# A decoder step on one core: the feed-forward's tokens split 300/220, with one 440-column matmul over the high and low activations of the 220

## The chip, the cores and the metric

The kernel runs on one core of one Trainium2 chip. The metric is device time in microseconds of one execution; the figure of a kernel is the median of its timed runs. The five engines of the core are named as in the profile: PE (TensorE, with its weight loads as PEld), DVE (VectorE), ACT (ScalarE), POOL (GpSimd) and SP (SyncE, which here issues the weight transfers).

## The reference

One layer of a decoder with two groups of heads side by side (a gated convolution and windowed attention), over 528 prompt positions (16 learned ones, 512 tokens) and 8 sample tokens, in float32, model width 2048. The change concerns the feed-forward at its end:

```
D_FF = ((8 * D_MODEL + 767) // 768) * 256          # 5632

def swiglu(hn, w_gate, w_up, w_down):
    return (jax.nn.silu(hn @ w_gate) * (hn @ w_up)) @ w_down

hp = hp + merge_groups(bg, cy, ao, conv_norm_g[l], attn_norm_g[l], w_out[l])
hp = hp + swiglu(rms_norm(hp, norm2_g[l]), w_gate[l], w_up[l], w_down[l])
```

The 16 learned positions drop out after attention, so the feed-forward has 512 + 8 = 520 tokens.

## The kernel before

**High and low parts.** Matmuls run in float32r, a rounded float32. To keep float32 accuracy each operand is split: ACT writes the rounded high part (`w_hi`, line 779), DVE subtracts it from the raw value to get the low part (`w_lo`, line 1013). A product is three matmul passes that add up in PSUM: high weights with high activations, high weights with low activations, low weights with high activations. Activations live as `a_hi` and `a_lo` (16 blocks of 128 model rows by 536 tokens, the 520 of the feed-forward from column 16 on) and, inside the feed-forward, as `f_hi` and `f_lo` (4 blocks by 520 tokens).

**Units.** A unit is a weight slab of 128 output columns over the whole width: 16 blocks k of 128x128 weights in one of two slots. `unit` (line 379 on) does for each k the three passes, and each pass twice, over two halves of the tokens (h = 0, 1): 260 columns each in the feed-forward, into the two PSUM banks of `pu[slot]`. That is six matmuls a weight block, and each loads its 128x128 weights anew. Line 406 is the matmul of all units.

**Feed-forward.** The 44 slabs of 128 inner columns go in 11 chunks c of four (f = 0 to 3). For each f PE does a gate unit in slot 0 and an up unit in slot 1. DVE multiplies the gate's banks by the norm (line 1297), ACT applies Silu (973), POOL multiplies by the norm (1525), DVE multiplies the up unit's banks by that (1303), ACT rounds the product into `f_hi` (976), DVE writes `f_lo` (1305). Behind each of its two products DVE also makes the low part of the next weights of that slot. After four f the chunk goes through the down projection: 16 output tiles of 128 (d, o), each 4 blocks k by three passes by two halves, line 687, into one of four pairs of banks (`pair[q]`, two in `pu`, two in `pa`). The first two tiles are begun with k = 0 to 2 (`down_start`), since the last block waits for the `f_lo` of f = 3. DVE adds each tile to the residual `res` (line 1318). In the last chunk only the two pairs in `pu` are used, and each finished tile is transposed by PE (738, 739) between the tiles, then scaled by DVE.

**Order.** Each engine's program is written out by hand and runs in that order. Banks are handed back by counters `free0` to `free3`, which DVE raises after it read a pair; finished units by `unit_done` and `down_done`; weights by `hi_made` and `lo_made`. SP loads the raw weights of a half slab when `lo_made` says that the old ones are used.

## Time and profile before

| | us |
|---|---|
| median of the timed runs (3 runs, 2253.7 to 2258.81) | 2255.86 |
| span of the profiled execution | 2252.2 |
| PE busy / PEld busy | 2217.3 / 2189.5 |
| DVE busy | 930.2 |
| ACT busy | 591.9 |
| POOL busy | 362.8 |

The span is that of one profiled execution, from its first to its last instruction; the timed runs also hold what lies around it. Times in rows are counted from the span's start. "Busy" of PE means that at least one matmul is under way; matmuls overlap, so that a duration of one is longer than the distance to the next, and it is the distance that adds up. L406 is line 406 of the kernel. A group such as `pu<-a_hi,w_hi 128*128 128x260` is a matmul with 128x128 weights that streams 260 columns.

### The profile page before, as it was taken

The page shows a single profiled execution, that of the slowest core. Times are in us where ns is not written, and L with a number is a line of the kernel's source. Part 1 is how long each engine was busy: PE and PEld are TensorE (multiplying, and loading weights), DVE is VectorE, ACT ScalarE, POOL GpSimd, SP SyncE. Part 2 cuts the span into 40 slices and gives each one's busy share as a digit, 9 for nine tenths or more (in the row PEclk, how much of TensorE's full clock was granted, in tenths as well). Part 3 has the DMA queues.
Part 4 walks back from the last instruction along what each step waited for, and adds up shares of the span by engine and source line. Part 5 has one row for each costly group of instructions (what it writes and reads, how often), then busy time and mean ns, then how long its engine had stood idle before and what let it go on. Part 6 is the DMA issues. An engine that isn't in the chain of part 4 may idle for free.

```text
span 2252.2 us, 43181 instructions
## 1 busy us (share of the span) xinstructions
PE 2217.3 (98%) x18357; PEld 2189.5 (97%) x18357; DVE 930.2 (41%) x1099; ACT 591.9 (26%) x780; POOL 362.8 (16%) x310
## 2 busy tenths in 40 slices
PE   7999999999999999999999999999999999999997
PEld 6999999999998999999999999999999999999997
DVE  6743444547446343333433334333343333334335
ACT  4232323243113212212122222222212222221221
POOL 6121212425665000000000000000000000000024
PEclk9999999999999999999999999999999999999998
DMA  8422222322343323233332323223233232332222
GB/s 246 151 69 84 75 84 82 114 81 82 112 114 104 96 94 91 93 94 93 93 93 93 91 90 94 80 96 89 93 93 93 93 93 93 89 91 94 83 91 77
DMA packets 325754, 217.43 MB, mean 97 GB/s; under 512 B 7294, under 2 KB 296678, under 8 KB 325496
## 3 DMA queue, kind: packets, MB, share of 16 engines
q1 hardware_dynamic: 318496, 201.61, 29.9%
q0 software_dynamic: 2048, 8.21, 1.2%
q10 hardware_dynamic: 5160, 6.88, 0.9%
q8 instruction: 39, 0.64, 0.1%
q14 instruction: 11, 0.09, 0.0%
HBM read 207.80 MB, written 10.95 MB: 97 GB/s over the span
## 4 chain that ended last, share of the span: by engine, by line
PE 96%; DVE 2%; POOL 0%; ACT 0%; DMA 0%; issue 0%; ACTq 0%; DVEq 0%; POOLq 0%
PE pu L406 66%; PE pu L687 12%; PE pa L687 10%; PE pa L406 4%; DVE a_lo L1127 1%; PE pa L509 1%; PE pu L529 1%; PE pu L439 1%; PE pa L518 1%; PE pa L738 0%; DVE w_lo L1020 0%; DVE a_hi L1029 0%; DMA cvs<-conv_w 0%; DVE w_lo L1013 0%; DVE a_lo L1032 0%; PE pa L424 0%
## 5 line engine op out<-in xcount | busy, mean ns | idle before, releaser
L406 PE MATMUL pu<-a_hi,w_hi 128*128 128x260 f32 (+2 forms) x4160 | 840.3, 283 | 0.8 <-ACT cvs L824 0.5
L406 PE MATMUL pu<-a_lo,w_hi 128*128 128x260 f32 (+2 forms) x4160 | 839.2, 283 | 0.0
L406 PE MATMUL pu<-a_hi,w_lo 128*128 128x260 f32 (+2 forms) x4160 | 835.9, 282 | 0.0
L406 PEld LDWEIGHTS pu<-a_hi,w_hi 128*128 128x128 f32 x4160 | 640.3, 189 | 13.3 <-issue 11.7
L406 PEld LDWEIGHTS pu<-a_hi,w_lo 128*128 128x128 f32 x4160 | 643.3, 189 | 0.0
L406 PEld LDWEIGHTS pu<-a_lo,w_hi 128*128 128x128 f32 x4160 | 639.3, 188 | 0.0
L1013 DVE TENSOR_TENSOR w_lo<-w_raw,w_hi 128x1024 fp32r<-128x1024 f32 x364 | 464.8, 1317 | 186.8 <-ACT w_hi L779 181.3
L779 ACT ACTIVATE w_hi<-w_raw 128x1024 fp32r<-128x1024 f32 x364 | 364.3, 1048 | 671.6 <-PE pa L687 365.9
L1525 POOL TENSOR_TENSOR xs<-xs,rstd 128x520 f32<-128x520 f32 x44 | 57.9, 1317 | 1389.8 <-ACT xs L973 1389.8
L687 PE MATMUL pu<-f_hi,w_hi 128*128 128x260 f32 x768 | 155.8, 284 | 0.0
L687 PE MATMUL pu<-f_hi,w_lo 128*128 128x260 f32 x768 | 154.7, 283 | 0.0
L687 PE MATMUL pu<-f_lo,w_hi 128*128 128x260 f32 x768 | 154.0, 282 | 0.0
L1297 DVE TENSOR_TENSOR xs<-pu,rstd 128x520 f32<-128x520 f32 x44 | 30.8, 699 | 297.9 <-PE pu L406 297.4
L1303 DVE TENSOR_TENSOR xs<-pu,xs 128x520 f32<-128x520 f32 x44 | 30.8, 700 | 282.5 <-PE pu L406 282.5
L976 ACT ACTIVATE f_hi<-xs 128x520 f32 x44 | 28.1, 640 | 395.0 <-DVE xs L1303 395.0
L687 PE MATMUL pa<-f_hi,w_lo 128*128 128x260 f32 x640 | 129.0, 283 | 0.0
L687 PE MATMUL pa<-f_hi,w_hi 128*128 128x260 f32 x640 | 128.9, 283 | 0.0
L687 PE MATMUL pa<-f_lo,w_hi 128*128 128x260 f32 x640 | 128.2, 281 | 0.0
L1318 DVE TENSOR_TENSOR res<-pa,res 128x520 f32<-128x520 f32 x80 | 56.0, 700 | 173.9 <-PE pa L687 173.9
L687 PEld LDWEIGHTS pu<-f_hi,w_hi 128*128 128x128 f32 x768 | 118.3, 188 | 0.3
L973 ACT ACTIVATE xs<-xs 128x520 f32<-128x520 f32 x44 | 28.1, 638 | 343.7 <-DVE xs L1297 343.7
L687 PEld LDWEIGHTS pu<-f_lo,w_hi 128*128 128x128 f32 x768 | 118.0, 188 | 0.0
(206 smaller groups left out, 1803.0 us busy)
## 6 DMA issues: line engine op xcount, KB each, us to landing
w_raw<-w_gate SPq DMA_DIRECT2D x88, 512.0 KB, 4.6
w_raw<-w_up SPq DMA_DIRECT2D x88, 512.0 KB, 4.4
w_raw<-w_down SPq DMA_DIRECT2D x88, 512.0 KB, 4.0
w_raw<-w_in SPq DMA_DIRECT2D x72, 512.0 KB, 4.9
w_raw<-w_out SPq DMA_DIRECT2D x32, 512.0 KB, 3.9
q_s<-x_t POOLq DMA_DIRECT2D x16, 260.0 KB, 3.7
y_prompt<-y_nat SPq DMA_DIRECT2D x8, 512.0 KB
res<-x_prompt SPq DMA_DIRECT2D x4, 768.0 KB, 7.4
```

What stands on the lines that cost most here:

```text
L406: last = mm(outs[h], wt[:, slot, w], a[:, k, col0 + h * n:col0 + h * n + n], start=start and i == 0, stop=stop and i == 2)
L439: last = mm(pu[slot][:, h, 0:W_KV], wt[:, slot, k * P:k * P + P], a[:, k, h * W_KV:h * W_KV + W_KV], start=k == 0 and i == 0, stop=k == KT ...
L509: last = mm(s_ps[:, 2 * pr + hh, :], q_s[r, hh, P * i:P * i + P], k_g[r, P * i:P * i + 256], start=hh == 0, stop=True, skip_group_check=True)
L687: last = mm(pair[q][:, h, 0:W_OUT], wt[:, slot, 512 * k + P * o:512 * k + P * o + P], a[:, k, h * W_OUT:h * W_OUT + W_OUT], start=k == 0 a ...
L779: act.activation(w_hi[:, slot, part], w_raw[:, slot, part], ACT.Copy).then_inc(s.hi_made, 1)
L973: act.activation(t_a, t_c, ACT.Silu).then_inc(s.silu_made, 1)
L976: act.activation(f_hi[:, bass.ds(f, 1), :].rearrange("p a n -> p (a n)"), t_c, ACT.Copy).then_inc(s.f_hi_made, 1)
L1013: dve.tensor_tensor(w_lo[:, slot, part], w_raw[:, slot, part], w_hi[:, slot, part].bitcast(F32), ALU.subtract).then_inc(s.lo_made, 1)
L1297: dve.tensor_tensor(halves(t_c), pu[0][:, :, 0:W_OUT], halves(rstd[:, 0:OUT]), ALU.mult).then_inc(free[0], 1)
L1303: dve.tensor_tensor(halves(t_c), pu[1][:, :, 0:W_OUT], halves(t_a), ALU.mult).then_inc(free[1], 1)
L1318: dve.tensor_tensor(r, pair[q][:, :, 0:W_OUT], r, ALU.add).then_inc(free[q], 1)
L1525: pool.tensor_tensor(t_a, t_a, rstd[:, 0:OUT], ALU.mult).then_inc(s.silu_scaled, 1)
```

## The change

Of the 520 tokens of the feed-forward the first 300 are now the head and the last 220 the tail. `a_hi`, `a_lo` become one tensor `a_hl` with the high and the low part behind each other, and `f_hi`, `f_lo` one tensor `f_hl`. For each weight block a new helper, `head_tail`, issues five matmuls: high weights over the high head (300 columns, bank 0), high weights over the high and the low tail in one matmul of 2 x 220 = 440 columns (bank 1, columns 0 to 219 and 220 to 439), high weights over the low head (300), low weights over the high head (300), low weights over the high tail (220, onto columns 0 to 219 of bank 1). The sum of the tail's two halves is left to DVE: its product becomes one over the head, one over the 440 columns into a scratch (`t_hl`), a wait on its own counter and an addition of 220 (`scaled_sum`); the addition into `res` becomes three steps with a wait. ACT waits for the new counter `tail_summed` in place of the bank counters. Units outside the feed-forward keep `unit`.

```diff
+HEADT, TAILT = 300, 220
...
-            a_hi = sb(c1, "a_hi", [P, KT, TOK], F32R)
-            a_lo = sb(c1, "a_lo", [P, KT, TOK], F32R)
+            a_hl = sb(c1, "a_hl", [P, 2, KT, TOK], F32R)
+            a_hi, a_lo = a_hl[:, 0], a_hl[:, 1]
...
+        t_hl = cy[:, 0:2 * TAILT].rearrange("p (a n) -> p a n", a=2)
...
+            def head_tail(banks, w_h, w_l, hl, col0, start, stop):
+
+                head, tail = slice(col0, col0 + HEADT), slice(col0 + HEADT, col0 + HEADT + TAILT)
+                both = banks[:, 1, 0:2 * TAILT].rearrange("p (a n) -> p a n", a=2)
+                mm(banks[:, 0, 0:HEADT], w_h, hl[:, 0, head], start=start, stop=False)
+                mm(both, w_h, hl[:, :, tail], start=start, stop=False)
+                mm(banks[:, 0, 0:HEADT], w_h, hl[:, 1, head], start=False, stop=False)
+                mm(banks[:, 0, 0:HEADT], w_l, hl[:, 0, head], start=False, stop=stop)
+                return mm(banks[:, 1, 0:TAILT], w_l, hl[:, 0, tail], start=False, stop=stop)
...
+                    last = head_tail(pu[slot], w_hi[:, slot, w], w_lo[:, slot, w], a_hl[:, :, k, :], N_META,
+                                 k == 0, k == KT - 1)
...
-                unit(m, 1, N_META, W_OUT)
+                ffn_unit(m, 1)
...
-                    for i, (wt, a) in enumerate([(w_hi, f_hi), (w_hi, f_lo), (w_lo, f_hi)]):
-                        for h in range(2):
-                            last = mm(pair[q][:, h, 0:W_OUT], wt[:, slot, 512 * k + P * o:512 * k + P * o + P],
-                                      a[:, k, h * W_OUT:h * W_OUT + W_OUT],
-                                      start=k == 0 and i == 0, stop=k == FT - 1 and i == 2)
+                    w = slice(512 * k + P * o, 512 * k + P * o + P)
+                    last = head_tail(pair[q], w_hi[:, slot, w], w_lo[:, slot, w], f_hl[:, :, k, :], 0,
+                                 k == 0, k == FT - 1)
...
-                act.wait_ge(s.free0, 8 * c + f + 27)
+                act.wait_ge(s.tail_summed, 2 * (4 * c + f) + 1)
...
+            def scaled_sum(banks, by, bank_free, count):
+
+                dve.tensor_tensor(t_c[:, 0:HEADT], banks[:, 0, 0:HEADT], by[:, 0:HEADT], ALU.mult)
+                dve.tensor_tensor(t_hl, banks[:, 1, 0:2 * TAILT].rearrange("p (a n) -> p a n", a=2),
+                                  by[:, HEADT:OUT].unsqueeze(1).to_broadcast([P, 2, TAILT]),
+                                  ALU.mult).then_inc(bank_free, 1)
+                dve.wait_ge(bank_free, count)
+                dve.tensor_tensor(t_c[:, HEADT:OUT], t_hl[:, 0, :], t_hl[:, 1, :], ALU.add).then_inc(s.tail_summed, 1)
...
-                dve.tensor_tensor(halves(t_c), pu[0][:, :, 0:W_OUT], halves(rstd[:, 0:OUT]),
-                                  ALU.mult).then_inc(free[0], 1)
+                scaled_sum(pu[0], rstd, free[0], 8 * c + f + 27)
...
-                r = halves(res[:, 4 * d + o, :])
-                dve.tensor_tensor(r, pair[q][:, :, 0:W_OUT], r, ALU.add).then_inc(free[q], 1)
+                r = res[:, 4 * d + o, :]
+                dve.tensor_tensor(r[:, HEADT:OUT], pair[q][:, 1, 0:TAILT], r[:, HEADT:OUT],
+                                  ALU.add).then_inc(s.tail_added, 1)
+                dve.tensor_tensor(r[:, 0:HEADT], pair[q][:, 0, 0:HEADT], r[:, 0:HEADT], ALU.add)
+                dve.wait_ge(s.tail_added, 16 * c + 4 * d + o + 1)
+                dve.tensor_tensor(r[:, HEADT:OUT], pair[q][:, 1, TAILT:2 * TAILT], r[:, HEADT:OUT],
+                                  ALU.add).then_inc(free[q], 1)
```

On PE, the end of an up unit and the first tile of the down projection, before (names are those of the memory: `pu<-a_hi,w_hi` writes `pu` from activations `a_hi` and weights `w_hi`; what the instruction waits for stands in brackets):

```order
L406 MATMUL pu<-a_hi,w_lo 128x260 x2
L722 REGISTER_ALU
L722 COMPARE_AND_BRANCH
L705 ISA
L700 ISA [waits lo_made]
L684 ISA [waits free0]
L687 MATMUL pu<-f_hi,w_hi 128x260 [waits f_lo_made]
L687 MATMUL pu<-f_hi,w_hi 128x260
L687 MATMUL pu<-f_lo,w_hi 128x260 x2
L687 MATMUL pu<-f_hi,w_lo 128x260 x2
```

The same place in the changed kernel:

```order
L395 MATMUL pu<-a_hl,w_lo 128x220
L750 REGISTER_ALU
L750 COMPARE_AND_BRANCH
L733 ISA
L728 ISA [waits lo_made]
L714 ISA [waits free0]
L391 MATMUL pu<-f_hl,w_hi 128x300 [waits f_lo_made]
L392 MATMUL pu<-f_hl,w_hi 128x440
L393 MATMUL pu<-f_hl,w_hi 128x300
L394 MATMUL pu<-f_hl,w_lo 128x300
L395 MATMUL pu<-f_hl,w_lo 128x220
```

The waits stand where they stood; of six matmuls of one width there are five of three widths, and the last one of a block is the shortest.

On DVE, one f of the feed-forward up to the low part of the product, before (`xs` holds `t_c` and `t_a`):

```order
L1297 TENSOR_TENSOR xs<-pu,rstd 128x520 [waits unit_done]
L1012 ISA
L1013 TENSOR_TENSOR w_lo<-w_raw,w_hi 128x1024 [waits hi_made]
L1012 REGISTER_ALU
L1013 TENSOR_TENSOR w_lo<-w_raw,w_hi 128x1024 [waits hi_made]
L1301 ISA
L1302 REGISTER_ALU [waits silu_scaled]
L1303 TENSOR_TENSOR xs<-pu,xs 128x520 [waits unit_done]
L1305 ISA [waits f_hi_made]
L1305 TENSOR_TENSOR f_lo<-xs,f_hi 128x520
```

The part from the up unit's product to the first addition in the changed kernel (`cvs` holds the scratch `t_hl`):

```order
L1324 TENSOR_TENSOR xs<-pu,xs 128x300 [waits unit_done]
L1325 TENSOR_TENSOR cvs<-pu,xs 128x440
L1329 TENSOR_TENSOR xs<-cvs 128x220 [waits free1]
L1341 ISA [waits f_hi_made]
L1341 TENSOR_TENSOR f_hl<-xs,f_hl 128x520
L1040 REGISTER_ALU
L1041 TENSOR_TENSOR w_lo<-w_raw,w_hi 128x1024 [waits hi_made]
L1040 REGISTER_ALU
L1041 TENSOR_TENSOR w_lo<-w_raw,w_hi 128x1024 [waits hi_made]
```

Each product of 520 columns is now 300, 440 and 220, the last behind DVE's own counter; the low part and the weight splits follow as before.

## Rows read from the trace of the kernel before

**Rows 1.** Page, parts 1 and 4: busy us (share) and instructions; chain shares.

```profile
PE 2217.3 (98%) x18357; PEld 2189.5 (97%) x18357; DVE 930.2 (41%) x1099; ACT 591.9 (26%) x780; POOL 362.8 (16%) x310
...
PE 96%; DVE 2%; POOL 0%; ACT 0%; DMA 0%; issue 0%; ACTq 0%; DVEq 0%; POOLq 0%
```

**Rows 2.** Chain that ended last, one chunk: start us, us, what.

```profile
1126.38 91.42 PE pu L406 x768
1217.80 5.76 PE pu L687 x48
1223.56 5.75 PE pa L687 x48
```

**Rows 3.** Busy time by stretch: gate and up, down; PEclk is the granted clock.

```profile
core 0: us, PE busy (x) PEld busy (x) DVE busy (x) ACT busy (x) POOL busy (x), PEclk, DMA share, GB/s
1126.40:1217.80 91.40, 91.40 (x770) 91.40 (x770) 27.64 (x27) 24.91 (x27) 5.27 (x4) 1.00 0.30 92
1217.80:1263.80 46.00, 46.00 (x386) 46.00 (x386) 21.07 (x25) 8.57 (x9) 0.00 (x0) 1.00 0.30 91
529.50:531.50 2.00, 2.00 (x11) 1.41 (x9) 2.00 (x4) 0.69 (x1) 0.55 (x1) 1.00 0.16 43
```

**Rows 4.** PE at 530 us: timeline (start, us), then line 634's durations (ns min/median/max).

```profile
530.46 1.04 PE L634 MATMUL pa<-acc_a,ones 128*128 128x260 f32 x4
...
L634 PE MATMUL pa<-acc_a,ones x4: 382/382/383, 530.5 to 531.1; 128*128 128x260 f32 x4
```

**Rows 5.** Timeline of PEld, weight loads of matmuls with eight columns.

```profile
505.18 2.98 PEld L583 LDWEIGHTS pa<-xs,kv 128*128 128x128 f32 x26
```

**Rows 6.** Line 583: durations ns min/median/max, first and last start.

```profile
L583 PEld LDWEIGHTS pa<-xs,kv x32: 188/192/302, 504.8 to 508.3; 128*128 128x128 f32 x32
L583 PE MATMUL pa<-xs,kv x32: 173/256/363, 505.0 to 508.3; 128*128 128x8 f32 x32
```

**Rows 7.** Timeline of PE, the end of a run of matmuls.

```profile
140.24 0.28 PE L406 MATMUL pu<-a_lo,w_hi 128*128 128x260 f32 x1
140.48 0.28 PE L406 MATMUL pu<-a_hi,w_lo 128*128 128x260 f32 x1
```

**Rows 8.** Timeline of PEld, the same place.

```profile
140.25 0.31 PEld L406 LDWEIGHTS pu<-a_hi,w_lo 128*128 128x128 f32 x2
140.69 0.64 PEld L529 LDWEIGHTS pu<-p_pt,v_g 128*64 128x64 f32 x8
```

**Rows 9.** Line 687: durations ns min/median/max, first and last start.

```profile
L687 PE MATMUL pu<-f_hi,w_hi x768: 277/283/368, 805.4 to 2233.2; 128*128 128x260 f32 x192
L687 PE MATMUL pu<-f_lo,w_hi x768: 278/282/289, 805.7 to 2233.4; 128*128 128x260 f32 x192
```

**Rows 10.** Chain that ended last, matmuls with 268 columns.

```profile
60.37 5.92 PE pu L406 x48
```

**Rows 11.** DVE by line from 850 us on: xcount | busy us, mean ns | idle before.

```profile
L1318 DVE TENSOR_TENSOR res<-pa,res 128x520 f32<-128x520 f32 x73 | 51.1, 700 | 158.7 <-PE pa L687 158.7
L1303 DVE TENSOR_TENSOR xs<-pu,xs 128x520 f32<-128x520 f32 x40 | 28.0, 700 | 257.8 <-PE pu L406 257.8
L1297 DVE TENSOR_TENSOR xs<-pu,rstd 128x520 f32<-128x520 f32 x40 | 28.0, 699 | 277.6 <-PE pu L406 277.6
L1345 DVE TENSOR_TENSOR y_s<-pa,g_fin 8x128 f32<-8x128 f32 x16 | 4.3, 269 | 0.0
```

**Rows 12.** Timeline of DVE ahead of down.

```profile
1217.84 0.70 DVE L1303 TENSOR_TENSOR xs<-pu,xs 128x520 f32<-128x520 f32 x1 [6.45 <-PE pu L406]
1219.47 0.70 DVE L1305 TENSOR_TENSOR f_lo<-xs,f_hi 128x520 f32 x1 [0.93 <-ACT f_hi L976]
1220.29 2.36 DVE L1013 TENSOR_TENSOR w_lo<-w_raw,w_hi 128x1024 fp32r<-128x1024 f32 x2
```

**Rows 13.** Timeline of ACT ahead of down.

```profile
1218.67 0.64 ACT L976 ACTIVATE f_hi<-xs 128x520 f32 x1 [9.00 <-DVE xs L1303]
```

**Rows 14.** Chain that ended last, last chunk.

```profile
2184.82 0.71 DVE res L1318
...
2189.21 0.44 PE pa L738 x4
...
2199.47 0.54 PE pa L738 x4
...
2213.24 0.54 PE pa L738 x4
...
2233.97 0.71 DVE res L1318
```

More of the change, by code:

```diff
@@ L184, in __init__ @@
         self.res_made = sem("res_made")
+        self.tail_summed = sem("tail_summed")
+        self.tail_added = sem("tail_added")
         self.silu_made = sem("silu_made")
@@ L244, in build @@
             sst = sb(c1, "sst", [P, 6])
-            a_hi = sb(c1, "a_hi", [P, KT, TOK], F32R)
-            a_lo = sb(c1, "a_lo", [P, KT, TOK], F32R)
+            a_hl = sb(c1, "a_hl", [P, 2, KT, TOK], F32R)
+            a_hi, a_lo = a_hl[:, 0], a_hl[:, 1]
         SHARED = (16 * KCOL + 16 * P) + PC + 5 * HEAD + 2 * TOK + 512 + 2048 + P + CT * 18
         with ExitStack() as c2:
-            f_hi = sb(c2, "f_hi", [P, FT, OUT], F32R)
-            f_lo = sb(c2, "f_lo", [P, FT, OUT], F32R)
+            f_hl = sb(c2, "f_hl", [P, 2, FT, OUT], F32R)
+            f_hi, f_lo = f_hl[:, 0], f_hl[:, 1]
             g_fin = sb(c2, "g_fin", [P, D_MODEL])
@@ L381, in _, with ffn_unit @@
             mm = nc.tensor.matmul
+            def head_tail(banks, w_h, w_l, hl, col0, start, stop):
[6 more added lines that the diff above has]
+                return mm(banks[:, 1, 0:TAILT], w_l, hl[:, 0, tail], start=False, stop=stop)
+            def ffn_unit(m, slot, inserts=None, ready=None):
+                for k in range(KT):
+                    if inserts and k in inserts:
+                        inserts[k]()
+                    if k == 0:
+                        pe.wait_ge(s.lo_made, 4 * m + 2 * slot + 1)
+                    if k == 8:
+                        pe.wait_ge(s.lo_made, 4 * m + 2 * slot + 2)
+                    if ready:
+                        pe.wait_ge(s.a_lo_made, ready + k)
+                    w = slice(k * P, k * P + P)
+                    last = head_tail(pu[slot], w_hi[:, slot, w], w_lo[:, slot, w], a_hl[:, :, k, :], N_META,
+                                 k == 0, k == KT - 1)
+                last.then_inc(s.unit_done, 1)
             def unit(m, slot, col0, n, inserts=None, ready=None, order=None, tell=False, split=False):
@@ L672, in gate_up @@
                 pe.wait_ge(s.free0, 8 * c + f + 26)
-                unit(m, 0, N_META, W_OUT, {12: norm_ffn} if first else None, ready=33 if first else None)
+                ffn_unit(m, 0, {12: norm_ffn} if first else None, ready=33 if first else None)
                 pe.wait_ge(s.free1, 8 * c + f + 26)
@@ L971, in gate_up @@
                 m = 6 * c + f + U_P3 // 2
-                act.wait_ge(s.free0, 8 * c + f + 27)
+                act.wait_ge(s.tail_summed, 2 * (4 * c + f) + 1)
                 act.activation(t_a, t_c, ACT.Silu).then_inc(s.silu_made, 1)
                 weights(m + 1, 0)
-                act.wait_ge(s.free1, 8 * c + f + 27)
+                act.wait_ge(s.tail_summed, 2 * (4 * c + f) + 2)
                 act.activation(f_hi[:, bass.ds(f, 1), :].rearrange("p a n -> p (a n)"), t_c,
@@ L1302, in gate_up @@
                 dve.wait_ge(s.unit_done, 2 * m + 2)
-                dve.tensor_tensor(halves(t_c), pu[1][:, :, 0:W_OUT], halves(t_a), ALU.mult).then_inc(free[1], 1)
+                scaled_sum(pu[1], t_a, free[1], 8 * c + f + 27)
                 dve.wait_ge(s.f_hi_made, 4 * c + f + 1)
```

## The prediction

> **What bounds the kernel now.** I read the busy times first, then the chain that ended last, then single instructions of the feed-forward. TensorE is busy 98% of the span and holds 96% of the chain; no other engine is above 41% [rows 1]. From 722 us on the chain is TensorE alone: eight gate and up units (768 matmuls) take 91.42 us and a tile group of the down projection 5.76 or 5.75 us for 48 [rows 2]. That is 91.42/768 = 119.0 ns for a 260-column matmul in gate and up, and (5.76+5.75)/96 = 119.9 ns in down, at a granted clock of 1.00, the 2.4 GHz level [rows 3]. Streaming 260 columns at 2.4 GHz is 108.3 ns, so 10.7 and 11.6 ns a matmul are something else. What that something is decides the change, since the columns of a weight block are 6 x 260 = 1560 before and 300+440+300+300+220 = 1560 after.
>
> Four readings bear on it. At the same clock, fp32 matmuls of 260 columns come every (1.04-0.382)/3 = 219 ns [rows 4]: two passes of 108.3 ns and only 2.6 ns more, although each loads its own weights too. Eight-column matmuls, with nothing to stream, come every (2.98-0.192)/25 = 111.5 ns (one load lasts 192) [rows 5, 6]: that is the floor that loading 128x128 weights sets. A 260-column matmul that has no load beside it (the next load begins at 140.69) lasts 0.28 us, like those with one [rows 7, 8]. And equal matmuls scatter from 277 to 289 ns (368 is one after a wait) [rows 9]. So I read the extra as small stalls inside the full-rate stream, not as a price per weight load and not as a wait for weights. (The ends of matmuls are modelled, so this rests more on spacings than on durations.) In the fp32r stretch with 268 columns the spacing is 5.92/48 = 123.3 ns [rows 10], 4.3 more for 8 columns: what it streams more is 3.3, so neither a fixed extra nor one per column is excluded by it.
>
> **The change, part by part.** There are 44 x 2 x 16 = 1408 weight blocks in gate and up and 11 x 16 x 4 = 704 in down, 2112 in all.
>
> *The matmuls.* With stalls in proportion to columns, gate and up lose (119.0-108.3-2.6)/260 = 0.0312 ns a column and down (119.9-108.3-2.6)/260 = 0.0345. A 300-column matmul then takes 125.0+2.6+9.4 = 137.0 ns (down 138.0), the 440-column one 183.3+2.6+13.7 = 199.7 (down 201.1). The 220-column one would stream in 91.7+2.6+6.9 = 101 ns, but the weights of the next block load beside it, and the floor is 111.5. A block in gate and up takes 3 x 137.0+199.7+111.5 = 722.0 against 6 x 119.0 = 714.2, 7.8 ns more; in down 726.5 against 719.4, 7.1 more. 1408 x 7.8 = 11.0 us and 704 x 7.1 = 5.0 us: +16.0 us. The bounds: if the extra is a fixed 10.7 (11.6) ns a matmul, a block is 712.7 (716.1), and the sum is -2.2-2.3 = -4.4 us; if nothing but 2.6 ns is left, it is -75.5 us (worked out below). I take the value per column because the rows at half the rate, with just as many matmuls and loads, have next to no extra.
>
> The floor is the term that speaks against this split. The Trainium skill ("TensorE: Matmul & The Clock Gate", LDWEIGHTS) gives a load as its columns over 1.2, so 107 ns for 128, longer than the 91.7 ns stream of 220 columns; the 111.5 ns of the trace agrees. With 107 in place of 111.5 the sum would be 2112 x 4.5 = 9.5 us lower.
>
> *DVE on gate and up.* One product over 520 columns, 699 or 700 ns, becomes 300, then 440, then an addition of 220. Between 128 columns (269 ns, on 8 partitions) and 520 (699) a column costs 1.10 ns [rows 11], which gives 458+611+370 = 1.44 us, and I add 0.1 for the wait on its own semaphore, a row that the trace lacks (0 to 0.2): +0.85 us before Silu or the high copy may begin. This is covered. Ahead of down it is tightest: the product begins at 1217.84 and the low part is written at 1219.47+0.70 = 1220.17, after the copy on ACT [rows 12, 13]. TensorE needs it after six block-tiles that begin at 1217.80 [rows 2], 36 x 0.1199 = 4.3 us, at 1222.1. 1.9 us of slack become about 1.0. The DVE queue behind it (two weight splits of 1.2 us, to 1222.65) has until the second group, 11.5 us after the first. POOL's scaling of the gate and SP's weight loads keep their places.
>
> *DVE on down.* An addition of 700 ns becomes 370+458+370 = 1.20 us and a wait, +0.55. Through the loop a bank is wanted again three tiles later (8.6 us), so it costs nothing there. In the last chunk, where two banks alternate, TensorE does wait for additions: at 2184.82 and at 2233.97 the chain runs through one [rows 14], +0.55 each. After a weight split the queue of DVE is late, and transposes that take 0.44 us elsewhere take 0.54 at 2199.47 and 2213.24: 0.1 of wait that grows by about 0.45 twice. Together +2.0 us.
>
> The sum is +18.0 us on the profiled execution's 2252.2. The three timed runs have their median 3.7 us above that span, which lies around it and does not change: 2255.9+18 = 2274 us.
>
> **The rivals.**
> *A fixed start price.* If the extra belongs to each matmul, five pay it in place of six, and the floor on the short one takes most of it back: -4.4+2.0 = -2.4, 2253.5 us. For it: the widths in the trace are too close to tell, as said. Against it: half-rate matmuls start as often without it. Chance 0.25; its own range, with the floor at a load's best, is 2238 to 2262.
>
> *The extra vanishes.* Stream (110.9 with 2.6) and load floor (111.5) are nearly equal at 260 columns; if the 119 come from that tie, longer streams are free of it: 3 x 127.6+185.9+111.5 = 680 a block, -34.0 x 1408 - 39.2 x 704 = -75.5 us, with the tail 2182. Against it: 268 columns cost more, not the same, and the stream without a load beside it is no shorter. Chance 0.10. The skill's page on TensorE (Back-to-back issue gap) has columns over 2.4 plus 2.5 ns for a warm matmul, which is this rival's price; the 119.0 ns of the trace does not agree with it at 260.
>
> *Five matmuls that act as six.* The 440 columns are two runs of 220 that lie a whole activation array apart. If the stream starts anew at the second run, it pays the start again: 10.7 ns x 2112 = 22.6 us on the fixed price, 2276; 2.6 ns, 5.5 us, on the forecast, 2279. No instruction of before reads in two such runs. Chance 0.10.
>
> *A short matmul at half rate.* No fp32r matmul under 260 columns is in the trace; if 220 go at the fp32 rate, 185.9 replaces 111.5: +74.4 x 2112 = +157 us, 2431. Chance 0.03.
>
> *A wait ahead of down.* If DVE's three steps take over 1.0 us more than I have them, TensorE waits at each of the 11 chunks; one us each is +11, 2285. Chance 0.07.
>
> **How the numbers follow.** The forecast has 0.45 and its own range 2262 to 2286. The range leaves out the two far cases (0.13) and the outer edges: 2238, the low end of the fixed price, to 2298, forecast, second start and waits together. About 0.2% (4.5 us) is what a measurement here can tell from no change: faster lies under 2251.4, slower over 2260.4. Faster: 0.10 and half of the fixed price, with a little from the forecast's lower edge, 0.25. Same: the other part of the fixed price and the lower edge, 0.17. Slower: 0.58.
>
> **What would show it.** In the profile after: the spacing from a 440-column matmul to its successor (199.7; 194 with a fixed price; 186 if the extra vanishes), from a 300-column one (137; 135.7; 127.6) and from the 220-column one (111.5; 101 if loads are hidden after all). Eight units should take about 128 x 722 = 92.4 us against 91.42. TensorE should still hold the chain, without idle time ahead of down. I am wrong if the long matmul costs clearly less per column than the 260 does.

## The result, and the profile after

The changed kernel takes 2284.89 us in the median of 4 runs (2283.66 to 2285.92), the kernel before 2255.2 beside it. The ratio is 1.0131 with a 95% interval of 1.0117 to 1.0145: slower by 1.3%, on the side forecast, 11 us above the forecast time and 1.1 us inside the upper end of the range. Medians and ratios in this text leave out two executions far from all others, one of 4392.08 us of the kernel before and one of 3030.13 us of the kernel with a stride of 2152 bytes.

The page of the changed kernel, busy times and chain shares, answers to [rows 1]:

```profile
PE 2246.1 (98%) x16245; PEld 2189.5 (96%) x16245; DVE 1057.0 (46%) x1627; ACT 592.0 (26%) x780; POOL 364.0 (16%) x310
...
PE 95%; DVE 3%; POOL 0%; ACT 0%; DMA 0%; issue 0%; ACTq 0%; DVEq 0%; POOLq 0%
```

2112 matmuls are gone, TensorE still holds the chain, and it is busy 28.8 us longer. The weight loads, one fewer a block, have the same busy time to a tenth: in the feed-forward of the kernel before a load was always under way; now there is idle time between them.

Busy time of one chunk, its eight gate and up units and then its down projection, answers to [rows 3]:

```profile
core 0: us, PE busy (x) PEld busy (x) DVE busy (x) ACT busy (x) POOL busy (x), PEclk, DMA share, GB/s
1135.14:1228.88 93.75, 93.75 (x642) 91.91 (x641) 32.76 (x43) 24.90 (x27) 5.24 (x4) 1.00 0.30 89
1228.88:1275.21 46.32, 46.32 (x322) 45.53 (x321) 26.94 (x57) 8.57 (x9) 0.00 (x0) 1.00 0.30 91
```

The clock is the same 1.00. Unrounded, gate and up take 93.746 us against 91.419 (a block 732.4 ns against 714.2) and down 46.321 against 45.987 (723.8 against 718.6). Over 11 chunks that is 25.6 + 3.7 = 29.3 us of the 31.3 by which the span grew (2283.5 against 2252.2). So the time came inside TensorE's own stream, seven eighths of it in gate and up. Of the other 2.0 us, 0.9 lie ahead of the feed-forward, whose first matmul starts at 722.4 us against 721.5 (the units there have the same matmuls, and in the later runs with the same places of the tiles or the 96-byte shift it starts anywhere from 721.8 to 723.1), and 1.1 come from the start of the last down projection on, beyond what its matmuls take longer.

One block of gate and up, matmuls and loads of the changed kernel in order of start (start, us):

```profile
1150.12 0.30 PE L393 MATMUL pu<-a_hl,w_hi 128*128 128x300 f32 x1
1150.12 0.19 PEld L394 LDWEIGHTS pu<-a_hl,w_lo 128*128 128x128 f32 x1
1150.26 0.30 PE L394 MATMUL pu<-a_hl,w_lo 128*128 128x300 f32 x1
1150.26 0.19 PEld L395 LDWEIGHTS pu<-a_hl,w_lo 128*128 128x128 f32 x1
1150.39 0.26 PE L395 MATMUL pu<-a_hl,w_lo 128*128 128x220 f32 x1
1150.39 0.19 PEld L391 LDWEIGHTS pu<-a_hl,w_hi 128*128 128x128 f32 x1
1150.49 0.31 PE L391 MATMUL pu<-a_hl,w_hi 128*128 128x300 f32 x1
1150.50 0.19 PEld L392 LDWEIGHTS pu<-a_hl,w_hi 128*128 128x128 f32 x1
1150.64 0.36 PE L392 MATMUL pu<-a_hl,w_hi 128*128 128x440 f32 x1
```

The load beside a matmul brings the weights of the next one, and normally starts with the matmul (2.5 to 3.2 ns behind it in the mean). Behind the 220-column matmul (line 395) the next one starts after only 0.10 us, but the load beside that one comes a hundredth later (10.4 ns in the mean), 0.11 after the load ahead, and that 300 (line 391) then lasts 0.01 longer and takes 0.15 us to the next, where the other 300s take 0.13 to 0.14. Means over the blocks of the second to the eleventh chunk: 101.3 ns behind the 220, 149.1 behind the 300 that follows, 203.4 behind the 440, 138.5 and 140.1 behind the other two 300s. In down (first to tenth chunk) they are 101.2, 148.5, 199.9, 136.3 and 137.8. So there is a floor that loading weights sets, 108.5 to 109.0 ns from one load to the next here, and it is booked on the next matmul.

DVE by line, from 850 us on (xcount | busy us, mean ns | idle before), answers to [rows 11]:

```profile
L1356 DVE TENSOR_TENSOR res<-pu,res 128x300 f32<-128x300 f32 x89 | 40.9, 460 | 0.0
...
L1354 DVE TENSOR_TENSOR res<-pu,res 128x220 f32<-128x220 f32 x88 | 33.6, 382 | 51.7 <-PE pu L395 51.7
L1358 DVE TENSOR_TENSOR res<-pu,res 128x220 f32<-128x220 f32 x89 | 33.5, 377 | 0.0
...
L1329 DVE TENSOR_TENSOR xs<-cvs 128x220 f32<-128x220 f32 x80 | 31.1, 388 | 2.8
...
L1325 DVE TENSOR_TENSOR cvs<-pu,xs 128x440 f32<-128x440 f32 x40 | 24.2, 606 | 0.0
L1324 DVE TENSOR_TENSOR xs<-pu,rstd 128x300 f32<-128x300 f32 x40 | 18.8, 470 | 268.2 <-PE pu L395 268.2
```

DVE ahead of down, whose first matmul starts at 1228.88, answers to [rows 12]:

```profile
1229.09 0.47 DVE L1324 TENSOR_TENSOR xs<-pu,xs 128x300 f32<-128x300 f32 x1 [6.03 <-PE pu L395]
1229.47 0.61 DVE L1325 TENSOR_TENSOR cvs<-pu,xs 128x440 f32<-128x440 f32 x1
1230.12 0.39 DVE L1329 TENSOR_TENSOR xs<-cvs 128x220 f32<-128x220 f32 x1
1231.46 0.70 DVE L1341 TENSOR_TENSOR f_hl<-xs,f_hl 128x520 f32 x1 [0.96 <-ACT f_hl L1004]
```

The low part is there at 1232.16; TensorE wants it six blocks after 1228.88, 6 x 0.724 = 4.34 us later, at 1233.2. The slack is 1.1 us, and PE has no idle time there.

The end of the chain in the last chunk (start, us), answers to [rows 14]:

```profile
2264.53 0.39 DVE res L1354
2264.92 0.38 DVE res L1356
2265.30 0.31 DVE res L1358
2265.65 0.66 PE pa L766 x4
```

The additions on the chain take 1.1 us where the one of before took 0.71.

### The profile page after: what moved, and what is told of

Read it like the earlier page. It is cut to its first block, busy times and chain, and to the rows that moved or that the text cites. A ratio compares the mean times of both kernels' runs of the same rounds, so it can differ in the third digit from the quotient of the medians.

```text
span 2283.5 us, 39733 instructions
## 1 busy us (share of the span) xinstructions
PE 2246.1 (98%) x16245; PEld 2189.5 (96%) x16245; DVE 1057.0 (46%) x1627; ACT 592.0 (26%) x780; POOL 364.0 (16%) x310
## 4 chain that ended last, share of the span: by engine, by line
PE 95%; DVE 3%; POOL 0%; ACT 0%; DMA 0%; issue 0%; ACTq 0%; DVEq 0%; POOLq 0%
PE pu L436 21%; PE pu L392 16%; PE pu L391 12%; PE pu L393 11%; PE pu L394 11%; PE pu L395 8%; PE pa L436 4%; PE pa L392 3%; PE pa L391 2%; PE pa L394 2%; PE pa L393 2%; PE pa L395 1%; DVE a_hl L1155 1%; DVE a_hl L1057 1%; PE pa L539 1%; PE pu L559 1%
## 5 line engine op out<-in xcount | busy, mean ns | idle before, releaser
L392 PE MATMUL pu<-a_hl,w_hi 128*128 128x440 f32 x1408 | 514.5, 365 | 0.0
L436 PE MATMUL pu<-a_hl,w_hi 128*128 128x260 f32 (+2 forms) x2688 | 440.2, 286 | 0.7 <-ACT cvs L852 0.5
L391 PE MATMUL pu<-a_hl,w_hi 128*128 128x300 f32 x1408 | 440.0, 313 | 0.0
L394 PE MATMUL pu<-a_hl,w_lo 128*128 128x300 f32 x1408 | 426.0, 303 | 0.0
L393 PE MATMUL pu<-a_hl,w_hi 128*128 128x300 f32 x1408 | 425.1, 302 | 0.0
L436 PEld LDWEIGHTS pu<-a_hl,w_hi 128*128 128x128 f32 x2688 | 369.7, 189 | 13.0 <-issue 11.7
L395 PE MATMUL pu<-a_hl,w_lo 128*128 128x220 f32 x1408 | 372.4, 264 | 0.0
L394 PEld LDWEIGHTS pu<-a_hl,w_lo 128*128 128x128 f32 x1408 | 265.5, 189 | 20.0
L436 PE MATMUL pu<-a_hl,w_lo 128*128 128x260 f32 (+2 forms) x1344 | 271.7, 284 | 0.0
L392 PEld LDWEIGHTS pu<-a_hl,w_hi 128*128 128x128 f32 x1408 | 269.7, 192 | 0.1
L393 PEld LDWEIGHTS pu<-a_hl,w_hi 128*128 128x128 f32 x1408 | 266.6, 189 | 0.0
L395 PEld LDWEIGHTS pu<-a_hl,w_lo 128*128 128x128 f32 x1408 | 266.0, 189 | 0.0
L391 PEld LDWEIGHTS pu<-a_hl,w_hi 128*128 128x128 f32 x1408 | 265.9, 189 | 0.1
L436 PEld LDWEIGHTS pu<-a_hl,w_lo 128*128 128x128 f32 x1344 | 208.7, 189 | 0.0
L392 PE MATMUL pu<-f_hl,w_hi 128*128 128x440 f32 x384 | 139.0, 362 | 0.0
L1004 ACT ACTIVATE f_hl<-xs 128x520 f32 x44 | 28.1, 640 | 407.7 <-DVE xs L1329 407.7
```

The source lines that it names most:

```text
L391: mm(banks[:, 0, 0:HEADT], w_h, hl[:, 0, head], start=start, stop=False)
L392: mm(both, w_h, hl[:, :, tail], start=start, stop=False)
L393: mm(banks[:, 0, 0:HEADT], w_h, hl[:, 1, head], start=False, stop=False)
L394: mm(banks[:, 0, 0:HEADT], w_l, hl[:, 0, head], start=False, stop=stop)
L395: return mm(banks[:, 1, 0:TAILT], w_l, hl[:, 0, tail], start=False, stop=stop)
L436: last = mm(outs[h], wt[:, slot, w], a[:, k, col0 + h * n:col0 + h * n + n], start=start and i == 0, stop=stop and i == 2)
```

## The experiments

Theory at the start: the forecast's own (stalls in proportion to columns, and the load floor under the 220). Rivals: a second start in the two-run 440, and DVE. Tables by stretch have the columns of the one above; where there are two lines for a kernel, the first is gate and up and the second down.

**Two runs or one.** The 440 columns come as neighbours of the high part, in place of two runs.

```diff
-                both = banks[:, 1, 0:2 * TAILT].rearrange("p (a n) -> p a n", a=2)
...
-                mm(both, w_h, hl[:, :, tail], start=start, stop=False)
+                mm(banks[:, 1, 0:2 * TAILT], w_h, hl[:, 0, col0:col0 + 2 * TAILT], start=start, stop=False)
```

> Asks whether the 440 columns cost a second start because they lie in two runs. The 440-column matmul reads 440 neighbouring columns of the high part instead (so the low part of the last 220 tokens is left out of the product); all else as in the change. In the changed kernel its successor starts 203.4 ns later in gate and up and 199.9 ns in down. Theory (stalls in proportion to columns, and the load floor under the 220): the spacing stays within 3 ns of these, time 2279 to 2291 us. Rival (each run pays a start of 10.7 ns): 193 and 189 ns, 2112 x 10.7 = 22.6 us less than the change, about 2262 us.

Measured: 2282.78 us, ratio 1.0119 (1.0103 to 1.0134).

```profile
1135.24:1228.46 93.22, 93.22 (x642) 91.61 (x641) 32.75 (x43) 24.90 (x27) 5.24 (x4) 1.00 0.30 90
1228.46:1275.06 46.60, 46.60 (x322) 45.77 (x321) 26.92 (x57) 8.57 (x9) 0.00 (x0) 1.00 0.31 90
```

The 440 takes 200.0 ns in gate and up (203.4 in two runs) and 202.7 in down (199.9). One goes down by 3.4 ns, a little more than the 3 allowed for, the other up by 2.8: the second run does not pay a start of 10.7 ns. Whether it pays one or two ns can't be told here, since its 440 columns also lie in other places of SBUF, and places turn out below to move times by as much.

**No matmul under the floor.** HEADT, TAILT = 264, 256: widths 264, 512, 264, 264 and 256, the computation complete.

```diff
-HEADT, TAILT = 300, 220
+HEADT, TAILT = 264, 256
```

> Head of 264 and tail of 256, nothing else changed: the short matmul has 256 columns, 106.7 ns of stream, and with stalls it lasts longer than the load floor of 111.5. Theory: the floor no longer binds, so a block is 650 + 5 x 2.6 + 1560 x (0.031 to 0.040) = 711 to 725 ns in gate and up (732.4 in the change, 714.2 before) and 711 to 717 in down (723.8 and 718.6); 2249 to 2272 us, most likely 2259. The first matmul of a block starts without the wait of some 10 ns that it has now. Rival (a fixed start per matmul, the floor unimportant): the block hardly moves from the change, 727 to 732 ns, 2275 to 2285 us.

Measured: 2251.35 us (11 runs), ratio 0.9981 (0.9971 to 0.9990). This is faster than both kernels.

```profile
1126.73:1218.12 91.39, 91.39 (x642) 85.92 (x641) 33.39 (x43) 24.92 (x27) 5.31 (x4) 1.00 0.30 92
1218.12:1263.69 45.57, 45.57 (x322) 42.70 (x321) 27.56 (x57) 8.56 (x9) 0.00 (x0) 1.00 0.31 92
```

A block takes 714.0 ns in gate and up, like the six matmuls, and 712.0 in down, 6.6 less: 11 x 0.416 = 4.6 us, nearly all that the chunks gain; the medians differ by 4.0. PEld now has 5.5 us of idle time in 91.4, where the change has 1.8, and no load is late: each starts 2.5 to 3.3 ns behind its matmul in the mean, behind the 256 too. The 512 takes 230.8 and 232.7 ns, 17.5 and 19.4 above its stream of 213.3, where 260 columns have 10.7 and 11.6: the extra grows with the columns and is no fixed price.

**The matmuls alone, and DVE alone.** First the change's five matmuls with DVE's steps as before (the two halves of the tail's sums are then not added up, and columns are mixed; ACT waits for the bank counters as before).

```diff
...
-                scaled_sum(pu[1], t_a, free[1], 8 * c + f + 27)
+                dve.tensor_tensor(halves(t_c), pu[1][:, :, 0:W_OUT], halves(t_a), ALU.mult).then_inc(free[1], 1)
...
-                r = res[:, 4 * d + o, :]
...
+                r = halves(res[:, 4 * d + o, :])
+                dve.tensor_tensor(r, pair[q][:, :, 0:W_OUT], r, ALU.add).then_inc(free[q], 1)
```

> Only the matmuls of the change: DVE reads 520 columns of the banks in one step for each product and each addition, as before (the tail's two halves are not added up and columns are mixed), and ACT waits for the bank counters as before. Theory (DVE's extra steps are covered in the loop and cost about 1 us in the last chunk): 2283 to 2285 us, block times of the change to 1 ns. Rival (DVE's steps hold TensorE up inside the loop): 5 us or more below the change.

Then six matmuls as before with the split steps on DVE, of which one is shown.

```diff
...
-                dve.tensor_tensor(halves(t_c), pu[1][:, :, 0:W_OUT], halves(t_a), ALU.mult).then_inc(free[1], 1)
+                scaled_sum(pu[1], t_a, free[1], 8 * c + f + 27)
...
```

> TensorE as before: six matmuls of 260 columns a weight block. Only VectorE is changed: where the kernel before has one step over both banks, this one has the change's split steps (300 and 440 columns and the 220 sum behind gate/up, three additions behind down), reading as many columns as the change does. The split of the columns does not fit the six matmuls, so the last columns' sums are not those of the reference. Theory: the steps lie under TensorE's next unit everywhere but at the end of the last token chunk; eight gate/up units stay at 91.4 us and a chunk's down at 46.0, and the time is 0.5 to 2 us above the kernel before (2256 to 2258). Rival (part of the change's 29 us comes from VectorE's extra steps, through PSUM banks that come free later or through its reads beside TensorE's writes): 5 to 15 us above before (2261 to 2271), with gate/up units that have become longer.

Measured: 2284.59 us, ratio 1.0123 (1.0107 to 1.0138), and 2256.31, ratio 1.0001 (0.9992 to 1.0011). One chunk of the first, then of the second:

```profile
1135.58:1229.33 93.75, 93.75 (x642) 91.94 (x641) 27.66 (x27) 24.90 (x27) 5.27 (x4) 1.00 0.29 89
1229.33:1275.65 46.32, 46.32 (x323) 45.53 (x321) 21.07 (x25) 8.56 (x9) 0.00 (x0) 1.00 0.30 91
```

```profile
1126.70:1218.12 91.42, 91.42 (x770) 91.42 (x769) 32.79 (x43) 24.91 (x27) 5.28 (x4) 1.00 0.30 92
1218.12:1264.11 45.99, 45.99 (x386) 45.99 (x385) 26.94 (x57) 8.58 (x9) 0.00 (x0) 1.00 0.30 91
```

With 5 us more of DVE's time in gate and up or 5 us less, the chunk is that of the same matmuls. By the spans DVE's part of the change is 0.8 us (2283.5 against 2282.7) and 1.3 (2253.5 against 2252.2). Counted from the start of the last down projection, which leaves out the scatter ahead of the feed-forward, it is 1.2 (74.13 against 72.92) and 0.8 (73.53 against 72.69).

**Without the 220.** The last matmul of a block is left out, and with it the small term of the tail.

```diff
...
-                mm(banks[:, 0, 0:HEADT], w_l, hl[:, 0, head], start=False, stop=stop)
-                return mm(banks[:, 1, 0:TAILT], w_l, hl[:, 0, tail], start=False, stop=stop)
+                return mm(banks[:, 0, 0:HEADT], w_l, hl[:, 0, head], start=False, stop=stop)
```

> The 220-column matmul (low weights, high tail) is left out, four matmuls a block; all else as in the change. Theory (loads of 111.5 ns set what the short one costs): 2112 x 111.5 = 235 us less than the change, about 2050 us, and the first 300 columns of a block no longer take 149 ns but about 138. Rival (it costs its own stream, 101.3 ns as its spacing reads): 214 us less, about 2071 us.

Measured: 2043.83 us, one run.

```profile
1070.68:1149.22 78.54, 78.54 (x514) 77.05 (x513) 32.78 (x43) 24.90 (x27) 5.26 (x4) 1.00 0.35 107
1149.22:1188.43 39.21, 39.21 (x258) 38.37 (x257) 26.83 (x57) 8.56 (x9) 0.00 (x0) 1.00 0.36 107
```

In down a block falls from 723.8 to 612.7: the 220 cost 111.1 ns, the floor, as forecast. The first 300 falls back from 149.1 to 138.8 in gate and up, so that there too the 220 and its wait are worth 101.3 + 149.1 - 138.8 = 111.6 ns. But a block falls from 732.4 to 613.6: 118.8 ns, 7 more than the floor. These 7 sit on the 440 (203.4 to 200.0) and the two other 300s (138.5 and 140.1 to 137.4 each). This was the part to explain.

**Is it late loads?** Two kernels go to 240 columns, where stream and floor meet. One splits 280/240, complete:

```diff
-HEADT, TAILT = 300, 220
+HEADT, TAILT = 280, 240
```

> The change with the tokens split 280/240: matmuls of 280, 480, 280, 280 and 240 columns, the computation complete. At 240 columns the floor of a weight load (111.5 ns) and the price by columns (100 + 2.6 + 0.0312 x 240 = 110.1 ns) nearly meet. Theory as in the prediction: 3 x 128.0 + 217.6 + 111.5 = 713.1 ns a block in gate/up (eight units 91.3 us) and 3 x 128.9 + 219.2 + 111.5 = 717.4 in down, so a time of 2253 to 2257 us, no different from the kernel before. Rival (a matmul that ends ahead of its successor's weight load costs more than the floor, as the 118.8 ns say that the 220 cost in gate/up where only 111.5 were forecast; here some 7 ns a block again): 720 ns in gate/up, eight units 92.2 us, and 2263 to 2268 us.

The other keeps 300/220 and lets only the last matmul stream 240:

```diff
-                return mm(banks[:, 1, 0:TAILT], w_l, hl[:, 0, tail], start=False, stop=stop)
+                wide = slice(col0 + HEADT - 20, col0 + HEADT + TAILT)
+                return mm(banks[:, 1, 0:TAILT + 20], w_l, hl[:, 0, wide], start=False, stop=stop)
```

> The change, with the last matmul of a weight block streaming 240 columns in place of 220: the 20 columns ahead of the tail come along, so the bank's sums are not those of the reference. All else, the 300s and the 440 with their addresses, is as in the change; a block streams 20 columns more. Theory (what the 220 costs above its floor in gate/up, 118.8 against 111.5 ns, comes from ending ahead of its successor's weight load; at 240 columns the split 280/240 showed no late load): the 240 takes 109 to 112 ns, the 300 behind it falls from 149 to 137 to 139, a gate/up block takes 722 to 726 ns though it streams more (eight units 92.4 to 92.9 us against 93.75), down stays within 723 to 728, and the time falls to 2270 to 2277 us. Rival (the excess lies in the streams of 300 and 440 columns and their addresses, whatever the last matmul does): the first 300 falls by 10 and the last matmul grows by 10, the block stays at 731 to 734 ns, eight units 93.6 to 94.0 us, the time 2282 to 2287 us.

Measured: 2257.46 us, ratio 1.0013 (1.0003 to 1.0023), and 2276.15 us, ratio 1.0090 (1.0074 to 1.0107). Gate and up of each:

```profile
1127.67:1219.29 91.62, 91.62 (x642) 87.84 (x641) 33.08 (x43) 24.91 (x27) 5.25 (x4) 1.00 0.30 92
```

```profile
1133.61:1226.52 92.90, 92.90 (x642) 91.36 (x641) 32.75 (x43) 24.90 (x27) 5.24 (x4) 1.00 0.30 90
```

280/240 has a block of 715.8 in gate and up and 718.1 in down, near the 713.1 and 717.4 that the forecast's prices give; the time is 0.5 us above what was expected, and 0.1% above the kernel before. With 300, 440, 300, 300 and 240 columns a block takes 725.8: it streams 20 columns more than the change and takes 6.6 ns less. That looked like the proof for late loads. It was not, as the next kernels show: the 240 and the 300 behind it take 112.1 + 138.5 = 250.6, as the 220 and its 300 do (250.4), and what is saved sits on the 440 (199.5) and the 300 of the low weights (137.2), whose addresses are those of the change.

**Is it where the columns lie?** Blocks are not alike: of the sixteen contraction tiles of a unit the eighth and the sixteenth take 750.0 ns, the others 721.7 to 736, the same in every unit. Tiles lie 2144 bytes apart, 96 more than a multiple of 256, so that their places within 256 bytes repeat after eight tiles, as the times do. One kernel shifts all activations by 96 bytes:

```diff
+            sb(c1, "a_pad", [P, 24])
             a_hl = sb(c1, "a_hl", [P, 2, KT, TOK], F32R)
```

> The change with 96 bytes of unused SBUF ahead of the activations of gate/up. In the changed kernel the gate/up weight blocks are not alike: of the sixteen contraction tiles of a unit the eighth and the sixteenth take 750.0 ns, the others 721.6 to 736, the same in every unit, and from the second on they repeat after eight tiles. A tile's columns lie 2144 bytes behind those of the tile ahead, that is 96 bytes more than a multiple of 256. Theory (the stall of a matmul is set by where its columns lie in SBUF): a shift by 96 bytes moves the whole pattern by one tile, so that the seventh and the fifteenth take about 750 ns and the eighth and sixteenth what the first of the next eight took (about 732); the mean of a block stays at 732 (eight units 93.5 to 94.0 us, time within 3 us of 2285). Rival 1 (set by where the weights lie, or by when in a unit the matmul comes): the slow blocks stay the eighth and the sixteenth, and all times stay within 0.1 us a unit. Rival 2 (set by how the addresses of columns and weights stand to each other): a pattern that is no shift of the old one, and a mean of a block that moves by more than 3 ns.

Measured: 2285.42 us, ratio 1.0133 (1.0113 to 1.0153). One stretch for each of the tiles six to nine of a unit, first of the changed kernel, then shifted (first column: the stretch, and its us):

```profile
1150.49:1151.22 0.73, 0.73 (x7) 0.72 (x6) 0.73 (x1) 0.54 (x1) 0.03 (x1) 1.00 0.00 0
1151.22:1151.95 0.73, 0.73 (x7) 0.71 (x6) 0.73 (x2) 0.00 (x0) 0.00 (x0) 1.00 0.00 0
1151.95:1152.70 0.75, 0.75 (x7) 0.73 (x6) 0.75 (x1) 0.00 (x0) 0.00 (x0) 1.00 0.00 0
1152.70:1153.44 0.74, 0.74 (x7) 0.72 (x6) 0.03 (x1) 0.00 (x0) 0.00 (x0) 1.00 0.33 86
```

```profile
1149.11:1149.84 0.73, 0.73 (x7) 0.71 (x6) 0.73 (x1) 0.54 (x1) 0.03 (x1) 1.00 0.00 0
1149.84:1150.59 0.75, 0.75 (x7) 0.73 (x6) 0.75 (x2) 0.00 (x0) 0.00 (x0) 1.00 0.00 0
1150.59:1151.33 0.73, 0.73 (x7) 0.72 (x6) 0.73 (x1) 0.00 (x0) 0.00 (x0) 1.00 0.00 0
1151.33:1152.06 0.73, 0.73 (x7) 0.72 (x6) 0.03 (x1) 0.00 (x0) 0.00 (x0) 1.00 0.45 132
```

The slow block moves from the eighth tile to the seventh (750.0 again), and eight units take 93.755 us. With the same matmuls, the time of a block goes with the place of its columns in SBUF, and neither with which of the sixteen weight blocks it has nor with its turn. (The weights stayed where they were, and their blocks lie 512 bytes apart: the place of the columns by itself and their place against the weights are not told apart.) In the kernel before it is alike. Its tiles three to six of a unit:

```profile
1139.07:1139.79 0.71, 0.71 (x8) 0.71 (x7) 0.00 (x0) 0.71 (x2) 0.49 (x1) 1.00 0.00 0
1139.79:1140.50 0.71, 0.71 (x8) 0.71 (x7) 0.29 (x1) 0.71 (x2) 0.71 (x1) 1.00 0.00 0
1140.50:1141.22 0.72, 0.72 (x8) 0.72 (x7) 0.72 (x1) 0.62 (x1) 0.12 (x1) 1.00 0.00 0
1141.22:1141.93 0.70, 0.70 (x8) 0.70 (x7) 0.70 (x2) 0.00 (x0) 0.00 (x0) 1.00 0.00 0
```

Its tiles lie 2144 bytes apart too, and take 702 to 725 ns, but in another pattern: the first, third, fifth and so on 720.3 in the mean, those between them 708.1.

Then two kernels with other places, a stride of 2152 bytes, with 220 columns (complete) and with 240 (this one also has the wide last matmul of the kernel with 240 above):

```diff
-            a_hl = sb(c1, "a_hl", [P, 2, KT, TOK], F32R)
-            a_hi, a_lo = a_hl[:, 0], a_hl[:, 1]
+            a_hl = sb(c1, "a_hl", [P, 2, KT, TOK + 2], F32R)
+            a_hi, a_lo = a_hl[:, 0, :, 0:TOK], a_hl[:, 1, :, 0:TOK]
```

> The change, computation complete, with two unused columns behind each contraction tile's activations of gate/up: tiles lie 2152 bytes apart in place of 2144, so their columns start at 32 places within 256 bytes where they start at eight in the change. Matmuls, their order and the down projection are as in the change. Left open so far: the 6.6 ns that a gate/up block takes more with a last matmul of 220 columns than of 240 (732.4 against 725.8), which sit on the 440 (203.4 against 199.5) and the 300 of w_lo (140.1 against 137.2), while down has the same late load and no such excess (723.8 against 724.3 with 240). Theory (the excess is a matter of the few places where gate/up's columns lie, in which late loads meet the streams badly): with other places it shrinks, the block takes 724 to 729 ns, eight units 92.7 to 93.3 us, the time 2270 to 2280 us. Rival (it comes with late loads in gate/up wherever the columns lie): the block stays at 731 to 734 ns, eight units 93.5 to 94.0 us, the time 2281 to 2288 us.

> The same stride of 2152 bytes, with the last matmul of a block streaming 240 columns as in the kernel named last_240_columns (the small term of the tail then adds other tokens' sums). Theory (where no load is late, places matter little): a block of gate/up stays within 3 ns of the 725.8 at the old stride, eight units 92.5 to 93.3 us. Rival (the stride itself costs or saves whatever the last matmul does): the block moves by as much as the one with 220 columns does.

Measured: 2284.73 us (three runs), ratio 1.0133 (1.0112 to 1.0153), and 2290.13 us (one run). Tiles five to eight of a unit with 220 columns:

```profile
2130.59:2131.31 0.72, 0.72 (x7) 0.71 (x6) 0.36 (x1) 0.72 (x2) 0.72 (x1) 1.00 0.00 0
2131.31:2132.05 0.74, 0.74 (x7) 0.72 (x6) 0.74 (x1) 0.56 (x1) 0.05 (x1) 1.00 0.00 0
2132.05:2132.76 0.71, 0.71 (x7) 0.70 (x6) 0.71 (x2) 0.00 (x0) 0.00 (x0) 1.00 0.00 0
2132.76:2133.51 0.75, 0.75 (x7) 0.73 (x6) 0.75 (x1) 0.00 (x0) 0.00 (x0) 1.00 0.00 0
```

The time of the first is above what the theory gave, because the units ahead of the feed-forward read the same columns (48 of their matmuls take 5.82 us in the mean, where they took 5.71) and end 5.3 us later (727.7 us against 722.4). The block of gate and up takes 728.7 with 220 columns, within what the theory gave, and 731.4 with 240: here 20 columns more cost 2.6 ns, and the loads behind the 220 are as late as in the change (the 300 behind it takes 147.9). So what the 240 saved at the old stride was not the price of being late; my theory of the kernel with 240 had the right numbers for a wrong reason. Both expectations for 240 missed: its block moved by 5.6 ns, up, where the one with 220 columns moved by 3.7, down. The mean hides two kinds of tile. Every second one starts 8 bytes off the places of the others, and those take 737.0 ns, the others 720.5 (with 240 columns 739.2 and 723.5). That the 8 bytes are the reason is likely and not shown: the two kinds of tile in the kernel before, all of them on multiples of 16, differ by 12 ns.

So the last two keep away from the 8 bytes, or put them into the kernel before. The first of them adds 16 bytes behind every second tile and is complete (the helper class that finds a tile is left out):

```diff
...
-            a_hl = sb(c1, "a_hl", [P, 2, KT, TOK], F32R)
...
+            a_pairs = sb(c1, "a_hl", [P, 2, KT // 2, 2 * TOK + 4], F32R)
...
```

> The change, computation complete, with 16 unused bytes behind every second contraction tile's activations of gate/up. In the kernel with a stride of 2152 bytes every second tile starts 8 bytes off a multiple of 16, and those blocks take 737 ns in the mean, the others, on multiples of 16 (at other places than in the change), 720.5; in the change all start on multiples of 32 and the mean is 732.4. Here all tiles start on multiples of 16 and lie at ten places within 256 bytes, most of them others than in the change. Theory (the 10.4 ns by which the change's gate/up block lies above the forecast's 722 are a matter of where its columns lie): a block takes 719 to 727 ns, eight units 92.0 to 93.1 us, the time 2267 to 2277 us. Rival (multiples of 32 and of 16 are alike, and 732 is the price of the three widths): the block takes 730 to 735 ns, eight units 93.4 to 94.1 us, the time 2281 to 2288 us.

The other is the kernel before with the stride of 2152 (`a_lo` in the same way):

```diff
-            a_hi = sb(c1, "a_hi", [P, KT, TOK], F32R)
...
+            a_hi = sb(c1, "a_hi", [P, KT, TOK + 2], F32R)[:, :, 0:TOK]
...
```

> The kernel before, six matmuls of 260 columns, computation complete, with gate/up's contraction tiles 2152 bytes apart in place of 2144: every second tile's columns start 8 bytes off a multiple of 16. With 300, 440 and 220 columns such tiles took 16 ns a block more than the others. Theory (the price of such places belongs to any full-rate stream): the odd tiles' blocks take 10 to 25 ns more than the even ones, the mean of a block rises from 714.2 to 718 to 727 ns, eight units 91.9 to 93.1 us. Rival (it belongs to the change's widths): even and odd tiles stay within 5 ns of each other, and eight units at 91.2 to 91.7 us.

Measured: 2275.83 us, ratio 1.0093 (1.0076 to 1.0110), and 2280.2 us (one run). Eight gate and up units of each:

```profile
2107.62:2200.42 92.80, 92.80 (x642) 91.29 (x641) 32.76 (x43) 19.77 (x23) 5.25 (x4) 1.00 0.30 91
```

```profile
2112.30:2205.49 93.19, 93.19 (x770) 93.19 (x769) 27.65 (x27) 19.78 (x23) 5.25 (x4) 1.00 0.30 90
```

With its columns at other multiples of 16, the change's block takes 725.0 ns, though the loads behind the 220 are still late (the 300 takes 149.9). The kernel before, with nothing changed but two unused columns a tile, takes 728.1 a block in place of 714.2: 735.9 for the tiles 8 bytes off, 720.2 for the others. All of the first kind (728.1 to 745.6) lie above every tile of the kernel before (702.0 to 725.0). The first kernel came out as the theory of places had it. The second did in the split of the tiles; its mean of a block is 1.1 ns and its eight units 0.1 us above what was expected.

## Why the prediction was right, and where its sizes were off

The side and the mechanism hold: five matmuls pay nearly the stalls of six, since stalls go with columns, and the short one adds the load floor. The time alone would not show it: the rival of a wait ahead of down had 2285 us. The spacings do. Mean ns of gate and up, by the prediction's steps:

| step | forecast | change | 16-byte places |
|---|---|---|---|
| 220 and the 300 behind it | 111.5 + 137.0 = 248.5 | 101.3 + 149.1 = 250.4 | 250.2 |
| 440 | 199.7 | 203.4 | 199.3 |
| 300, low head | 137.0 | 138.5 | 136.9 |
| 300, low weights | 137.0 | 140.1 | 138.6 |
| block | 722.0 | 732.4 | 725.0 |

- **The floor** was sized well: 111.1 ns in down. The way to see it was put wrongly. The prediction would have read 101 ns behind the 220 as hidden loads; it is 101 and the loads aren't hidden. The successor is recorded as starting on time, 99 ns after the load of its own weights began, and then everything behind it comes some 10 ns later: the load beside it, and the matmul after it, 138.7 ns behind that load (beside the other 300s it is 136.2 and 137.0). That fits a successor that waits for its own weights; the weights of the matmul after it cannot be the wait, since their load has 138.7 ns and takes 109. That the wait is for the weights is read from these times, not shown by a run.
- **The stall per column in gate and up is the mis-sized term**, 0.0312 ns taken from before. The block came out 18.2 ns above before, not 7.8; over 1408 blocks the missing 10.4 are 14.6 us. They sit on the 440 (3.7), the two plain 300s (1.5 and 3.1) and the pair at the floor (1.9). Down rose by 3.7 us where 5.0 were forecast. What lies outside the stream rose by 2.0, the figure forecast for the tail, but by luck: the tail is 1.1 of it, and 0.9 is scatter ahead of the feed-forward. So the span grew by 31.3 us and not by 18.0. That the median lies only 11 us above the forecast is luck too. An execution takes 1.6 to 2.1 us more than its own span in all runs here; the 3.7 that the forecast carried over held also that the profiled execution of before was a quick one, and the 1.4 of the change that its profiled one was not. The 0.0312 is no constant: it is a mean over the eight places that the tiles have within 256 bytes, for matmuls of 260 columns, and with the change's widths the same eight take other times. At other places the change's matmuls come within 3 ns a block of the forecast, and the whole kernel at 2275.83 us; but three layouts gave 725.0, 728.7 and 732.4, and that one of them meets the 722.0 nearly does not make 0.0312 the right price there.
- **The rivals.** A fixed start price: no, 440 and 512 columns pay 16 to 20 ns and 260 pay 11. The extra vanishes: no, 512 columns take 230.8 ns; an estimate by the formula for a single warm matmul in the Trainium skill (TensorE: Matmul & The Clock Gate, Back-to-back issue gap) is 512/2.4 + 2.5 = 215.8, which the trace doesn't bear out. A second start: not one of 10.7 ns (-3.4 and +2.8 without it); one of 2.6 is not told from the effect of places. Half rate for a short matmul: no, 101 ns. A wait ahead of down: no, 1.1 us of slack are left where 1.0 was forecast.
- **DVE** behaved as costed (470, 606 and 388 ns against 458, 611 and 370, and 0.04 us of idle time where 0.1 was allowed for the wait), covered everywhere but at the end, where it is 0.8 to 1.2 us and not 2.0.

What stays open is why places that are all multiples of 16 bytes differ (716.7 to 735.9 with 16 bytes added, 721.7 to 750.0 in the change, 702.0 to 725.0 before), and why a last matmul of 240 columns saves 6.6 ns at one set of places and costs 2.6 at another. The pair of the last matmul and the 300 behind it takes nearly the same in all five (250.0 to 251.6 ns), so the floor is not what differs; at the old places it is the 440 and a 300 that change, though their own addresses don't. Place and timing act together there; no run parts them.

## What to carry to other kernels

Replacing matmuls by fewer, wider ones gains little where the price goes with columns, and loses where one of the new ones is shorter than a weight load: keep every full-rate matmul at or above that floor (here some 240 columns: of the three splits tried, 300/220 lost 1.3%, 280/240 0.1%, and 264/256 won 0.2%). A spacing below the floor doesn't show that a load is hidden; add the next matmul's spacing before you judge. And before a price per column is carried from one set of widths or places to another, look at whether equal matmuls repeat a pattern by tile: if they do, the addresses are part of the price.

## What was not expected of the hardware

- The scatter of equal full-rate fp32r matmuls, which the prediction read from [rows 9] in down (277 to 289 ns), is no noise in gate and up: the times are the same in every unit, tile by tile, and move with the address of the columns by 96 bytes (750.0 ns at the eighth tile, then at the seventh).
- Tiles whose columns start 8 bytes off a multiple of 16 took 16 ns more in a block of 1560 columns than those between them (737.0 against 720.5, and 735.9 against 720.2 with six matmuls). The Trainium skill (Advanced Engine Details and Errata, SBUF Cachelines) has 16-byte lines in SBUF and full performance for accesses that hit the same line. These 16 ns do not speak against it, but the spread among multiples of 16 is as large, and that it does not explain.
- Two unused columns a tile made the kernel before 24.6 us slower (2280.2 in one run against 2255.58), nearly as much as the whole change (29.7): 11 x 1.77 = 19.5 us in gate and up, and most of the rest in the units ahead, which end some 6 us later (the feed-forward starts at 727.8 us against 721.5).
